# Adding gated expert products straight into the residual, and another order for the final norm

### What is the reference?

```python
def rmsnorm(x, w):
    y = xf * lax.rsqrt(jnp.mean(xf * xf, axis=-1, keepdims=True) + EPS)
    return (y * w).astype(x.dtype)

def moe_ffn(h, w_router, b_router, w1, w3, w2):
    ...
    for e in range(N_EXPERTS):
        act = jax.nn.silu(t @ w1[e]) * (t @ w3[e])
        y = y + comb[:, e:e + 1] * (act @ w2[e])

def trunk(x, c, ...):
    ...
    h = rmsnorm(x, norm2_w[l]) * (1 + sc2) + sh2
    x = x + g2 * moe_ffn(h, w_router, b_router, w1[l], w3[l], w2[l])
    return rmsnorm(x, final_norm_w), ...
```

### What was edited?

`yacc` goes: for every pair and block VectorE now multiplies the prompt columns by the gate and adds them to `xT` in one operation, multiplies the 32 sample columns by their gates into a small buffer `smp`, and after every fourth block adds four blocks of `smp` to `xT`. The last combine begins with its first four blocks when the first half of `y_e` is there, and rotates over three PSUM banks. At the end unscaled blocks of `xT` are turned, in two halves of 512 features; ScalarE squares each turned block (tokens on partitions) with a row sum; VectorE multiplies it by the final norm's weight as a row (broadcast to 128 partitions by a new transfer ahead of the experts) into `y_tok`; the inverse root then scales whole rows of `y_tok` in SBUF, one block of tokens on ScalarE and two on VectorE, and each block has a store of its own, the first issued by ScalarE. The number of passes is read ahead of the experts. Some load semaphores are merged.

```diff
+LAST_BANKS = (7, 0, 1, 7, 0, 1, 7, 0)
+FIN_BANKS = ((2, 3), (4, 5), (6, 1))
...
-            sp.wait_ge(fin_cp, 6)
-            for i, (t0, n) in enumerate(CHUNKS[:2]):
-                sp.dma_start(o["y_prompt"][0, t0:t0 + n, :], y_tok[0:n, i, :]).then_inc(st_y, 16)
-            sp.dma_start(o["y_sample"].rearrange("b l d -> (b l) d"), y_tok[0:TS, 2, :]).then_inc(st_y, 16)
+            for i in (1, 2):
+                sp.wait_ge(fin_cp, i)
+                sp.dma_start(y_rows(i), y_tok[0:CHUNKS[i][1], i, :]).then_inc(st_y, 16)
...
+            g.dma_start(fnw_row, a["final_norm_w"].unsqueeze(0).to_broadcast([P, D])).then_inc(fnw_ld, 16)
...
             def last_combine(v):
+                pe.wait_ge(ye_ok, 2 * v + 1)
+                pe.wait_ge(pT_ok, v + 1)
+                combine(v, 0, 4, LAST_BANKS)
                 pe.wait_ge(ye_ok, 2 * v + 2)
-                pe.wait_ge(pT_ok, v + 1)
-                combine(v, 0, KD)
+                combine(v, 4, KD, LAST_BANKS)
...
-            for j in range(KD):
-                pe.wait_ge(fin_ok, j + 1)
-                for i, (t0, n) in enumerate(CHUNKS):
-                    last = tr(ps[0:n, 2 * i + j // 4, (j % 4) * P:(j % 4 + 1) * P], hT[:, j, t0:t0 + n])
...
+            for half in range(2):
+                for j in range(4 * half, 4 * half + 4):
+                    pe.wait_ge(x2_ok, 8 * PAIRS * passes + (j + 1))
+                    final_turn(j, 0)
+                    if j == KD - 1:
+                        pe.wait_ge(smp_ok, 2 * PAIRS * passes + 2)
+                    last = final_turn(j, 1)
+                    if j == 4:
+                        pe.wait_ge(smp_ok, 2 * PAIRS * passes + 1)
+                        pe.wait_ge(fin_ps, 1)
+                        for j0 in range(4):
+                            last = final_turn(j0, 2)
+                        last.then_inc(fin_ps, 1)
+                if half:
                     last.then_inc(fin_ps, 1)
+                    for j in range(4, KD):
+                        last = final_turn(j, 2)
+                last.then_inc(fin_ps, 1)
...
-            for j in range(KD):
-                act.wait_ge(x2_ok, j + 1)
-                f(hT[:, j, :], xT[:, j, :], ACT.Copy, scale=fnw[:, j:j + 1]).then_inc(fin_ok, 1)
-                f(sq_fin[:, j, :], xT[:, j, :], ACT.Square).then_inc(sq_ok, 1)
+            def token_squares(i, half):
+                n = CHUNKS[i][1]
+                return f(sq_fin[0:n, 2 * i + half, :], ps[0:n, FIN_BANKS[i][half], :], ACT.Square, accum_out=ssq[0:n, 3 * half + i:3 * half + i + 1]).then_inc(sq_ok, 1)
+
+            for half in range(2):
+                act.wait_ge(fin_ps, 2 * half + 1)
+                token_squares(0, half)
+                token_squares(1, half)
+                act.wait_ge(fin_ps, 2 * half + 2)
+                token_squares(2, half)
             rsqrt(tok_v, tok_rs)
-            act.wait_ge(fin_rs, 1)
-            act.wait_ge(fin_ps, 2)
-            for i, (t0, n) in enumerate(CHUNKS):
-                f(y_tok[0:n, i, 0:512], ps[0:n, 2 * i, :], ACT.Copy, scale=tok_rs[0:n, i:i + 1]).then_inc(fin_cp, 1)
+            act.wait_ge(fin_vec, 1)
+            link(f(y_tok[:, 0, :], y_tok[:, 0, :], ACT.Copy, scale=tok_rs[:, 0:1]))
+            act.dma_start(y_rows(0), y_tok[:, 0, :]).then_inc(st_y, 16)
...
                 for j in range(KD):
                     dve.wait_ge(cmb_ps, 8 * v_ + j + 1)
-                    tt(yacc[:, j, :], yacc[:, j, :], ps[:, CMB_BANKS[j], 0:T], ALU.add).then_inc(cmb_ok, 1)
+                    stt(xT[:, j, 0:TP], ps[:, banks[j], 0:TP], mod[:, 40 + j, 0:1], xT[:, j, 0:TP], ALU.mult, ALU.add).then_inc(x2_ok, 1)
+                    tt(sample(smp[:, j, :]), sample(ps[:, banks[j], TP:T]), per_sequence(mod[:, 40 + j, 1:NC]), ALU.mult).then_inc(cmb_ok, 1)
+                    if j % 4 == 3:
+                        jj = slice(j - 3, j + 1)
+                        dve.wait_ge(cmb_ok, 8 * v_ + (j + 9))
+                        tt(xT[:, jj, TP:T], xT[:, jj, TP:T], smp[:, jj, :], ALU.add).then_inc(smp_ok, 1)
...
-            link(tt(ys, ys, mod[:, 40:48, 1:NC].unsqueeze(3).to_broadcast([P, KD, NBATCH, LSAMP]), ALU.mult))
-            link(tt(xT[:, :, TP:T], xT[:, :, TP:T], yacc[:, :, TP:T], ALU.add))
-            for j in range(KD):
-                stt(xT[:, j, 0:TP], yacc[:, j, 0:TP], mod[:, 40 + j, 0:1], xT[:, j, 0:TP], ALU.mult, ALU.add).then_inc(x2_ok, 1)
...
-            for j in range(1, KD):
-                dve.wait_ge(sq_ok, 20 + j + 1)
-                last = tt(sq_fin[:, 0, :], sq_fin[:, 0, :], sq_fin[:, j, :], ALU.add)
...
+            for half in range(2):
+                for i in range(3):
+                    dve.wait_ge(sq_ok, 20 + 3 * half + i + 1)
+                    if (half, i) == (1, 2):
+                        link(tt(tok_v, ssq[:, 0:3], ssq[:, 3:6], ALU.add))
+                        ts(tok_v, tok_v, 1.0 / D, EPS, ALU.mult, ALU.add).then_inc(var_ok, 1)
+                    last = weighted(i, half)
+            link(last)
             dve.wait_ge(rs_ok, 5)
...
-            for i, (t0, n) in enumerate(CHUNKS):
-                ts(y_tok[0:n, i, 512:D], ps[0:n, 2 * i + 1, :], tok_rs[0:n, i:i + 1], None, ALU.mult).then_inc(fin_cp, 1)
+            for i in (1, 2):
+                n = CHUNKS[i][1]
+                ts(y_tok[0:n, i, :], y_tok[0:n, i, :], tok_rs[0:n, i:i + 1], None, ALU.mult).then_inc(fin_cp, 1)
```

More of the change, by code:

```diff
@@ L206, in hybrid_decoder_step @@
         b_ada, a_re, a_im = pc2[:, 0:48], pc2[:, 48:64], pc2[:, 64:80]
-        ld_x, ld_c, ld_par, ld_exp, ld_state, ld_bc, ld_rows, ld_wsm = (
-            sem(n) for n in ("ld_x", "ld_c", "ld_par", "ld_exp", "ld_state", "ld_bc", "ld_rows", "ld_w_small"))
+        ld_x, ld_c, ld_par, ld_exp, ld_state, ld_late, ld_rows = (
+            sem(n) for n in ("ld_x", "ld_c", "ld_par", "ld_exp", "ld_state", "ld_later", "ld_rows"))
         ld_h0 = [sem(f"ld_h0_{i}") for i in range(NH0)]
@@ L256, in hybrid_decoder_step @@
         w2_ps, ye_ok, cmb_ps, cmb_ok = sem("w2_ps"), sem("ye_ok"), sem("combine_ps"), sem("combine_ok")
-        x2_ok, fin_ok, fin_ps, fin_cp, fin_rs = sem("x2_ok"), sem("fin_ok"), sem("fin_ps"), sem("fin_cp"), sem("fin_rs")
+        x2_ok, fnw_ld, fin_ps, fin_cp, fin_vec = sem("x2_ok"), sem("final_norm_row"), sem("fin_ps"), sem("fin_cp"), sem("fin_vector")
+        smp_ok = sem("sample_added")
         st_conv, st_s5, st_hp, st_y = sem("st_conv"), sem("st_s5"), sem("st_ssm_prompt"), sem("st_y")
@@ L297, in hybrid_decoder_step @@
         y_tok = part(tok_r, 0, 3, D)
-        yacc = part(xbc_r, 0, KD, T)
+        smp = part(xbc_r, 0, KD, TS)
+        fnw_row = part(xbc_r, 256, D)
         selw = part(xbc_r, KD * T, 3, 2, CAP)
@@ L319, in hybrid_decoder_step, with y_rows @@
         r_ = part(z_r, 0, 40, 3 * NE)
-        sq_fin = part(ring, 0, KD, T)
+        sq_fin = part(ring, 0, 6, 512)
+        ssq = part(z_r, 40 * 3 * NE + 12, 6)
         score, sel, comb, posm, s_all = (r_[:, k, :].rearrange("p (c e) -> p c e", e=NE) for k in range(5))
+        def y_rows(i):
+            t0, n = CHUNKS[i]
+            return o["y_prompt"][0, t0:t0 + n, :] if i < 2 else o["y_sample"].rearrange("b l d -> (b l) d")
         tiles = ([("u", j) for j in range(UT)] + [("x", j) for j in range(XT)]
@@ L371, in later_parameters @@
                 for name, t_ in (("dt_bias", dtb), ("a_log", alog)):
[L372 to L375, removed]
+                    load(t_[:, :], a[name].to_broadcast([P, H]), ld_late)
+                load(brt[:, :], a["b_router"].unsqueeze(0).to_broadcast([P, NE]), ld_late)
+                load(w_dt[:, :, :], a["w_in"][0, :, IN_DT:IN_DT + H].rearrange("(k p) n -> p k n", p=P), ld_late)
+                load(w_rt[:, :, :], a["w_router"].rearrange("(k p) n -> p k n", p=P), ld_late)
             for n in range(N_UNITS):
@@ L660, in _ @@
                 tile(t)
-            pe.wait_ge(ld_wsm, 32)
+            pe.wait_ge(ld_late, 80)
             pe.wait_ge(par_ok, 2)
@@ L1004, in gathered_turn, with combine @@
                         last.then_inc(xe_ps, 1)
-            def combine(v, j0, j1):
+            def combine(v, j0, j1, banks=CMB_BANKS):
                 for j in range(j0, j1):
-                    if j == KD - 1:
-                        pe.wait_ge(cmb_ok, 8 * v + 8 + 1)
-                    mm(ps[:, CMB_BANKS[j], 0:T], y_e[:, j * P:(j + 1) * P], pT[:, :], True, True).then_inc(cmb_ps, 1)
+                    before = [i for i in range(j) if banks[i] == banks[j]]
+                    if before:
+                        pe.wait_ge(cmb_ok, 8 * v + 8 + before[-1] + 1)
+                    mm(ps[:, banks[j], 0:T], y_e[:, j * P:(j + 1) * P], pT[:, :], True, True).then_inc(cmb_ps, 1)
             def up(v, wi, half):
@@ L1061, in last_combine, with whole_pass @@
             def last_combine(v):
+                pe.wait_ge(ye_ok, 2 * v + 1)
+                pe.wait_ge(pT_ok, v + 1)
+                combine(v, 0, 4, LAST_BANKS)
```

(90 more changed lines are left out.)

### What does the profiler show before the change?

The page is one execution under the profiler, slowest core; times in us unless marked ns, Lnnn a source line. Parts: engine busy times, 40 slices in busy tenths (PEclk is TensorE's granted clock), DMA queues, the critical chain, the costliest instruction groups (busy, mean ns, idle before and its releaser), DMA issues. The chain is left out here.

```text
span 757.6 us, 9019 instructions
## 1 busy us (share of the span) xinstructions
PE 666.2 (88%) x3377; PEld 416.9 (55%) x3377; DVE 372.4 (49%) x950; ACT 140.8 (19%) x286; POOL 114.7 (15%) x180
## 2 busy tenths in 40 slices
PE   4899796999999899899999998769999878897993
PEld 3476575676767686456657775723434434343442
DVE  1599997577889344566563224521213213032045
ACT  4221223101001232222220013211111011011014
POOL 1000000479886022003000000010000000000000
PEclk9989897799999999788689999559999999999996
DMA  8989333032333510969445434948999999999701
GB/s 287 348 265 332 110 111 112 9 112 112 111 112 112 181 51 0 358 231 346 147 146 186 169 112 181 417 186 355 425 426 425 429 427 428 429 427 429 290 3 64
DMA packets 63658, 178.00 MB, mean 235 GB/s; under 512 B 9748, under 2 KB 27876, under 8 KB 57472
## 3 DMA queue, kind: packets, MB, share of 16 engines
q1 hardware_dynamic: 43716, 162.71, 55.4%
q10 hardware_dynamic: 18748, 10.54, 4.8%
q0 software_dynamic: 1152, 4.19, 1.4%
HBM read 170.04 MB, written 7.39 MB: 234 GB/s over the span
## 5 line engine op out<-in xcount | busy, mean ns | idle before, releaser
L556 PE MATMUL psum<-projection_region,ring 128*128 128x288 f32 x768 | 200.6, 421 | 13.3 <-ACT projection_region L1106 7.9
L556 PEld LDWEIGHTS psum<-projection_region,ring 128*128 128x128 f32 x768 | 149.1, 197 | 62.2 <-issue 21.1
L556 PE MATMUL psum<-ring,gate_region 128*64 128x512 f32 x448 | 142.8, 604 | 14.4 <-DMA mixer_region<-in_w 9.7
L1394 DVE TENSOR_TENSOR gate_region<-gate_region,psum 128x288 f32<-128x288 f32 (+1 forms) x16 | 12.0, 750 | 185.0 <-PE psum L556 161.7
L556 PEld LDWEIGHTS psum<-ring,gate_region 128*64 128x64 f32 x448 | 45.3, 139 | 83.0 <-issue 77.7
L1106 ACT ACTIVATE gate_region<-psum 128x512 f32<-128x512 f32 (+2 forms) x65 | 35.8, 564 | 291.0 <-PE psum L556 180.3
L556 PE MATMUL psum<-mixer_region,gate_region 128*64 128x512 f32 x256 | 84.1, 594 | 0.0
L540 POOL TENSOR_TENSOR gate_region<-group_key 128x1 f32<-128x1 f32 x8 | 1.5, 193 | 267.0 <-DVE gate_region L1922 158.7
L556 PE MATMUL psum<-mixer_region 128*32 128x256 f32 (+3 forms) x136 | 37.7, 489 | 0.5 <-PE psum L556 0.3
L1394 DVE TENSOR_TENSOR projection_region<-psum,mixer_region 128x256 f32<-128x256 f32 x64 | 27.1, 423 | 19.8 <-PE psum L556 14.8
L556 PEld LDWEIGHTS psum<-mixer_region,gate_region 128*64 128x64 f32 x256 | 27.5, 137 | 16.9 <-issue 16.9
(11 more groups left out here) (247 smaller groups left out, 816.7 us busy)
## 6 DMA issues: line engine op xcount, KB each, us to landing
ring<-in_w SPq DMA_DIRECT2D x28, 2048.0 KB, 18.3
mixer_region<-in_w SPq DMA_DIRECT2D x16, 2048.0 KB, 21.4
ring<-in_w_ada SPq DMA_DIRECT2D x12, 2048.0 KB, 9.8
ring<-in_w_in SPq DMA_DIRECT2D x10, 2048.0 KB, 8.9
projection_region<-in_w SPq DMA_DIRECT2D x4, 2048.0 KB, 25.9
ring<-in_w_glu SPq DMA_DIRECT2D x2, 2048.0 KB, 8.0
ring<-in_w_out_a SPq DMA_DIRECT2D x2, 2048.0 KB, 9.0
ring<-in_w_out SPq DMA_DIRECT2D x2, 2048.0 KB, 9.4
```

Source lines behind the costliest of these rows:

```text
L556: return nc.tensor.matmul(out, lhsT, rhs, start=first, stop=last, skip_group_check=True)
L1394: return v.tensor_tensor(out, x, y, op)
```

### What were the times without the change?

| what | value |
|---|---|
| median of 3 runs | 757.49 us (756.2 to 760.93) |
| the profiled execution: its own time | 759.36 us |
| its span in the profile | 757.6 us |
| busy: PE, DVE, ACT | 666.2, 372.4, 140.8 us |
| DMA share, 520 to 560 us and 640 to 680 us | 1.01, 1.01 |
| DMA share, 680 to 720, 720 to 740 us | 0.87, 0.01 |
| 740 us to the end (17.6 us): PE, DVE, ACT busy | 6.62, 10.29, 8.41 us |
| granted TensorE clock, 720 to 740 us, and after | 1.00, 0.60 |

### What was predicted before the run?

Expert weights' transfers bound about 520 to 715 us; the serial end chain (residual 740.0, squares 744.7, root 746.1, scaling 748.3, store 752.3 us) saves 5.3 us: 757.49 - 5.3 = 752.2 us, range 749.0 to 756.0.

### Did it help?

The edit hardly moved the run time (-0.47%).

The changed kernel took 756.96 us (median of 20 executions), the kernel before 760.0 us (also 20): the ratio is 0.9953, 95% interval 0.9934 to 0.9972, a saving of 3.6 us (2.1 to 5.0); the medians differ by 3.0. Ratios leave out executions in a slower state, and each run is compared with executions of the kernel before taken beside it (in the experiments their medians were 760.82 and 762.53 us), so a ratio is not the quotient of the medians given here.

A forecast was written before the change was run, and what follows sets the result against it.

The forecast's parts named there:

- The step that failed: At the end, after the residual near 740.0 us: turning half a row follows, then six squares, until about 744.7 us.
- the squares: At the end on ScalarE: six of 0.60 us or a little more, the new chain, until about 744.7 us.
- the final scaling: At the end: rows of 1,024 take some 2 us, like the 2.05 before, to 748.3 us.
- The additions: VectorE in the last pair: some 0.7 us a block instead of 0.47, about 5.8 us for eight and two sample additions.
- 2 us more per pair: VectorE's extra work in each expert pair, which should mostly hide under the expert weights' transfers.
- The other terms: Rest of the end chain: residual near 740.0, squares to 744.7, root to 746.1, scaling to 748.3, end 752.3 us.
- The residual was done: After the last combine, which begins without the copy: residual done near 740.0 us instead of 744.0.
- Sum, root and Newton step: At the end, after the squares: they take 1.4 us, to 746.1 us.
- From its end to the end of the kernel: After the final scaling at 748.3 us: the last store ends 4 us later, at 752.3 us.
- The level: Whole kernel: the 5.3 us saving was subtracted from a median before of 757.49 us, giving 752.2 us.
- The rival of the forecast: All eight pairs: VectorE's 2 us more per pair hold up w2 products, 768 us; slower by over 1%: chance 0.07.

### Why was the prediction too low?

The prediction was 752.2 us, a saving of 5.3 us on 757.49, with a range from 749.0 to 756.0 us and "within 1%" as the likeliest outcome. Measured were 756.96 us and a saving of 3.6 us (2.1 to 5.0): within 1% it was, but the time lies above the range.

**Main cause.** The change makes the residual ready 5.3 us sooner, but both halves of the end then wait for the same thing: TensorE's return from the jump over a second pass that isn't made. It stands idle for 2.98 us after the last combine, and its turns then run at a granted clock of 0.63 instead of 1.00. From the start of the last w2 product to the end the changed kernel takes 21.9 us and the kernel before 25.0. With the skipped pass taken out of TensorE's program the first square started 6.0 us after that product instead of 10.1, and the stretch fell from 21.9 to 19.6 us; taken out of VectorE's too, to 17.6 us. With the jump kept and only the skipped code cut to one wait it was 19.6 us as well, so it is the far target of the jump that costs and not the test and the jump; two transfers on an instruction queue go with it, which these kernels don't have.

**The step that failed.** The prediction let the turning follow the residual at once ("turning half a row follows, then six squares"), with no term for the jump between them, and had the squares done 12.1 us after the start of the last w2 product and the final scaling begun after 13.5 us. Measured were 13.9 us (the last row sum ended at 742.91) and 15.8 us (744.79). The jump stood in the kernel before as well, but there TensorE waited 3.75 us for ScalarE at that place, and taking the jump away from that kernel changed nothing (25.0 us, ratio 0.9998). A wait on the chain of waits had a second cause under it that would come up once the first was removed. With TensorE's jump removed the changed kernel began the final scaling after 13.5 us and ended after 19.6 us, where the prediction had 13.5 and 19.7; that agreement is luck, since VectorE's jump, also left out of the sum, then held the kernel up by another 2 us, and the other terms were too high by as much.

**The additions.** Forecast were 0.7 us of VectorE for a block and 5.8 us for the last pair's eight with the sample additions; measured were 0.49 us from block to block and 4.7 us in all (730.41 to 735.07), 0.9 us more than the 3.78 us of the kernel before, where the forecast allowed for 2 us more per pair. The lengths of the two operations, 0.48 and 0.18 us, were as read in the kernel before, but they overlap, so their sum was too high.

**The other terms.** With both jumps taken out the end took 17.6 us from the start of the last w2 product, 2.1 us less than the 19.7 of the forecast. The residual was done 1.4 us sooner than forecast, after 6.1 us instead of 7.4 (734.82 - 728.75). The squares took 3.5 us from there instead of 4.7, as the first one started (734.74) before the residual was done. Sum, root and Newton step took 2.0 us instead of 1.4 (1.85 in the kernel before, 748.81 to 750.66), and the final scaling 1.4 us instead of 2.2. From its end to the end of the kernel it was 4.7 us instead of 4.0. These errors worked the other way as a whole, and the jumps more than made up for them.

**The level.** The saving was subtracted from the median of three executions, 757.49 us; twenty have 760.0. With the measured median 5.3 us less would have been 754.7 us. So 2.5 us of the 4.8 us between forecast and result are the level, and the rest is the saving, 3.0 us by the medians (3.1 in the traces) instead of 5.3. Without the shift of the level the time would have lain inside the range, with the jump missing from the sum all the same.

**The parts don't add up.** The new residual with the old norm saved 3.0 us, the new norm with the old residual 3.6 us, and both 3.1. Of the 3.6 us 0.9 lie ahead of the norm: that kernel, too, reads the number of passes ahead of the experts, and VectorE begins the gates that much sooner after its last addition. With the new residual the final turns come 8.1 us after the last w2 product whichever norm follows (8.08 and 8.16), since the jump's return sets that moment, and the old norm's scaling and squares ran in the meantime; with the old residual they come 7.7 us after it (746.97 - 739.26), when the first block of the residual is ready.

**What held.** The rival of the forecast, that VectorE's longer work per pair would hold up the w2 products of all pairs (768 us), did not happen: the wait ahead of them in the last pair stayed 0.39 us, and from the landing of the first gathered rows to the last w2 product the kernel took 232.6 us instead of 231.7. The removal of the separate gates and of the sum over squared blocks from the chain is real: without the two jumps the stretch is 25.0 - 17.6 = 7.4 us shorter than before. Up to 1.2 us of this is not theirs, since in the kernel before VectorE stood idle for 1.23 us between its last addition and the gates, with the reading of the number of passes and a jump of its own.

**What stays open.** VectorE's idle time at its jump was 0.33 us with the old residual put back (745.23 to 745.56 us) and 2.66 us with the new one, when TensorE's jump was out of the way. The skipped code of VectorE is longer with the new additions, which fits, but neither its length nor a near target was tried on VectorE by itself. The stretches come from one profile of each kernel; they repeat where a jump changes nothing (25.0 us twice) and in the two kernels without TensorE's far jump (19.6 us twice). The last step, from 19.6 to 17.6 us, stands on the traces alone, as the intervals of the two ratios overlap (0.9877 to 0.9929 and 0.9818 to 0.9961).

### What carries over to other kernels?

When a change takes away a wait, ask what else the engine does in that time: a skipped run-time branch, hidden under a wait of 3.75 us, showed as 2.98 us of idle time and a lower clock as soon as that wait was gone. So keep the code that follows a rarely taken branch near, by a short body, or let the jump fall where its engine has to wait anyway. Two changes that each save 3 us save 3 us together when one later event gates both; and a forecast of half a per cent needs more than three executions under it.

### What did the runs show of the hardware?

- TensorE's return from a taken jump over a whole pass left it idle for 2.98 us, with two transfers on an instruction queue; over one instruction it left no idle time that can be seen and had no such transfers. VectorE's left it idle for 2.66 us.
- After those 2.98 us of idle time 24 turns of 128x128 ran at a granted clock of 0.63 in 4.43 us; straight after the combine they ran at 1.00 in 2.88 us. After 2.22 us of waiting for VectorE they ran at 0.64 in 4.40 us.
- VectorE overlaps a small operation with the large ones around it: 0.48 and 0.18 us long, the pair repeats every 0.49 us.
- A square with a row sum of 128x512 on ScalarE shows as 0.60 us and a read of the sum of 0.19 us, and two of them follow at 0.59 us (739.06, 739.65). Three copies without a row sum took 1.82 us in the kernel before, 0.61 us each, so the row sum is almost free.
